# Two decoder layers: strips of 32 for the 96+32 expert group, the two last groups in sequence, and the last group's weights in halves

**Profile.** How to read it: one execution, slowest core, us unless ns; L and a number is a source line. 1 busy time by engine, 2 the same in 40 slices (tenths; PEclk the granted TensorE clock), 3 DMA queues, 4 the chain that set the end, 5 groups by cost and what they waited for, 6 DMA issues and landing times.

```text
span 704.7 us, 9416 instructions
## 1 busy us (share of the span) xinstructions
PE 678.4 (96%) x3422; PEld 334.7 (47%) x3422; DVE 305.7 (43%) x793; ACT 164.5 (23%) x401; POOL 68.8 (10%) x94
## 2 busy tenths in 40 slices
PE   6999999899999999999999999999999999999996
PEld 3477545635444433344345855545544444243432
DVE  2268663644552222232252976456454233122233
ACT  2014442212211111111221054241211122011222
POOL 1046203000000000000010661210000000000000
PEclk9999999999999999999999999999999999999999
DMA  8990394289999999989999308833999999999893
GB/s 336 436 418 30 148 400 180 75 338 392 402 424 425 425 427 423 397 340 422 372 424 428 153 0 328 330 108 129 420 393 400 429 422 426 424 424 387 352 423 123
DMA packets 26624, 234.92 MB, mean 333 GB/s; under 512 B 2960, under 2 KB 3600, under 8 KB 5456
## 3 DMA queue, kind: packets, MB, share of 16 engines
q1 hardware_dynamic: 26576, 234.29, 80.8%
HBM read 233.23 MB, written 1.05 MB: 332 GB/s over the span
## 4 chain that ended last, share of the span: by engine, by line
PE 88%; DMA 5%; DVE 4%; issue 1%; SPq 1%; ACT 1%; DVEq 0%
PE bank L764 27%; PE bank L793 13%; PE bank L639 8%; PE bank L736 7%; PE bank L538 7%; PE bank L805 6%; PE bank L552 6%; PE bank L566 4%; DMA ring<-experts 3%; DMA ring<-w_in 2%; PE bank L778 1%; PE bank L622 1%; PE bank L754 1%; PE bank L780 1%; PE bank L608 1%
## 5 line engine op out<-in xcount | busy, mean ns | idle before, releaser
L764 PE MATMUL bank<-ring,tokens 128*64 128x512 f32 (+1 forms) x736 | 159.8, 597 | 0.0
L1368 DVE TENSOR_SCALAR slot_home<-bank 128x256 fp32r<-128x256 f32 x26 | 11.0, 425 | 189.8 <-PE bank L780 189.8
L793 PE MATMUL bank<-ring,act_turned 128*64 128x512 f32 (+1 forms) x368 | 81.7, 599 | 0.9 <-ACT act_turned L1647 0.9
L764 PEld LDWEIGHTS bank<-ring,tokens 128*64 128x64 f32 (+1 forms) x736 | 42.7, 125 | 83.6 <-issue 83.5
L764 PE MATMUL bank<-gate_up_slot,tokens 128*64 128x512 f32 (+1 forms) x160 | 70.7, 595 | 0.0
L764 PE MATMUL bank<-slot,tokens 128*64 128x512 f32 (+1 forms) x160 | 70.7, 595 | 0.0
L1647 ACT COPY act_turned<-bank 128x256 f32<-128x256 f32 x26 | 9.7, 373 | 258.6 <-PE bank L780 258.6
L736 PE MATMUL bank<-selection,token_parts 128*128 128x256 f32 x448 | 65.8, 292 | 0.0
L736 PEld LDWEIGHTS bank<-selection,token_parts 128*128 128x128 f32 x448 | 56.6, 190 | 18.2 <-issue 18.0
L639 PE MATMUL bank<-area,hT 128*128 128x512 f32 x128 | 59.8, 605 | 0.2
L538 PE MATMUL bank<-ring,hT 128*128 128x512 f32 x128 | 56.3, 595 | 2.2 <-DMA ring<-w_in 2.1
(11 more groups left out here) (265 smaller groups left out, 832.0 us busy)
## 6 DMA issues: line engine op xcount, KB each, us to landing
ring<-experts SPq DMA_DIRECT2D x76, 1024.0 KB, 12.9
ring<-experts SPq DMA_DIRECT2D x28, 2048.0 KB, 18.1
ring<-w_in SPq DMA_DIRECT2D x15, 1152.0 KB, 15.8
gate_up_slot<-experts SPq DMA_DIRECT2D x8, 2048.0 KB, 16.9
slot<-experts SPq DMA_DIRECT2D x8, 2048.0 KB, 16.2
slot<-experts SPq DMA_DIRECT2D x14, 1024.0 KB, 12.3
hT<-experts SPq DMA_DIRECT2D x10, 1024.0 KB, 11.4
area<-w_out SPq DMA_DIRECT2D x2, 4096.0 KB, 30.3
```

The lines of the kernel that those rows point to most:

```text
L764: mm = pe.matmul(bank[0][c:c + w, :], xT[:, p.par, k, p.off + c:p.off + c + w], up_w[slot_of(j)][:, k * 2 * FF:(k + 1) * 2 * FF], start=False,
L793: mm = pe.matmul(bank[1 + h][c:c + w, :], ag[:, k, c:c + w], down_w[slot_of(j)][:, k * D + h * 512:k * D + h * 512 + 512], start=(k == 0), ...
L1368: dve.tensor_scalar(home[:, :], bank[2][:, 0:SEQ], 0.0, None, ALU.is_gt).then_inc(home_ok.sem, 1)
```

**Timings so far.**

- time, median of 3: 709.29 us (707.64 to 710.87)
- profiled execution: 706.55 us, its span 704.7 us
- TensorE busy: 678.4 us (96%)
- VectorE, ScalarE, GpSimd busy: 305.7 (43%), 164.5 (23%), 68.8 (10%) us
- DMA: 234.92 MB, mean 333 GB/s
- granted TensorE clock: 0.999

**Reference program.**

```python
x = x + mix(rms_norm(x) @ w_in[l]) @ w_out[l]
h = rms_norm(x)
top_val, top_idx = lax.top_k(h @ router_w + router_b, 4)
gates = softmax(top_val)
# for each expert e among a token's four:
gu = h @ w_gate_up[e] + b_gate_up[e]          # 1024 -> 512
gate, up = minimum(gu[:256], 7), clip(gu[256:], -7, 7)
act = (up + 1) * gate * sigmoid(1.702 * gate)
x = x + gates[e] * (act @ w_down[e] + b_down[e])   # 256 -> 1024
```

**Modification.** Pieces of an expert's places are as wide as the narrowest expert of its group, so group 8 has four of 32 in place of 64 + 32 + 32; the other groups stay as they were. The second last group is turned, multiplied by its down weights and combined ahead of the last group's gate/up products. For the last group, gate/up weights come as four first halves (k 0 to 3) and then four second halves, and down weights likewise (h 0, then h 1), each with its own wait; the down weights are laid out by halves of the output for that. The down loads of the second last group are issued ahead of the last group's gate/up loads.

```diff
--- before.py
+++ after.py
@@ -73,7 +73,8 @@
         s0 = sum(len(w) for w in LAYOUT[:n])
         self.members = range(s0, s0 + len(self.widths))
         self.spans = [(s, sum(self.widths[:i]), self.widths[i]) for i, s in enumerate(self.members)]
-        self.tiles = [(s, c + a, min(w - a, 64)) for s, c, w in self.spans for a in range(0, w, 64)]
+        self.strip = min(self.widths)
+        self.tiles = [(s, c + a, self.strip) for s, c, w in self.spans for a in range(0, w, self.strip)]
         self.alike, self.w, self.e0 = len(set(self.widths)) == 1, self.widths[0], s0
         self.batch, self.first, self.off = n // 2, n % 2 == 0, n % 2 * P
         self.par = self.batch % 2
@@ -272,6 +274,7 @@
         loads = [sum(slot_of(s) == n for s in range(E)) for n in range(RING)]
         up_in = [counter(f"gate_up_slot{n}_landed", max(up_mark(j) for j in range(E) if slot_of(j) == n)) for n in range(RING)]
         down_in = [counter(f"down_slot{n}_landed", 16 * loads[n]) for n in range(RING)]
+        last_up_in, last_down_in = counter("last_group_up_first_halves", 64), counter("last_group_down_first_halves", 64)
         ms_ok = counter("squares_summed", 5)
         rstd_ok = counter("rstd_ready", 4)
         rstd_mid = counter("rstd_half", 5)
@@ -411,6 +414,12 @@
                 def load_down(j, e):
                     sp_.dma_start(down_w[slot_of(j)], one(experts, l * E + e)[:, GU:SLOT]).then_inc(down_in[slot_of(j)].sem, 16)
 
+                def load_last(j, e, first, of, done):
+                    for c, n in ((0, GU // 2), (GU // 2, GU // 2)) if of is up_w else ((0, D), (D, D)):
+                        if (c == 0) == first:
+                            at = c if of is up_w else GU + c
+                            sp_.dma_start(of[slot_of(j)][:, c:c + n], one(experts, l * E + e)[:, at:at + n]).then_inc(done.sem, 16)
+
                 load_up(0, expert(0))
                 load_down(0, expert(0))
                 load_up(4, expert(4))
@@ -436,6 +445,11 @@
                     for j in free_up:
                         ids_of[j] = expert(j)
                     free_down = [j for j in range(RING, E) if group_of[j - RING].n == g - 1]
+                    if g == GROUPS - 3:
+                        sp_.wait_ge(*dn_ps.at(l, 2 * g))
+                        for j in free_down:
+                            load_down(j, ids_of[j])
+                        free_down = []
                     in_parts = [j for j in free_up if up_pieces(j) == 2]
                     if in_parts:
                         sp_.wait_ge(*gu_half.at(l, g + 1))
@@ -443,6 +457,12 @@
                         load_up_part(j, ids_of[j], 0)
                     if free_up:
                         sp_.wait_ge(*gu_ps.at(l, g + 1))
+                    if g == GROUPS - 3:
+                        for j in free_up:
+                            load_last(j, ids_of[j], True, up_w, last_up_in)
+                        for j in free_up:
+                            load_last(j, ids_of[j], False, up_w, up_in[slot_of(j)])
+                        free_up = []
                     for j in free_up:
                         if j in in_parts:
                             load_up_part(j, ids_of[j], 1)
@@ -450,8 +470,14 @@
                             load_up(j, ids_of[j])
                     if free_down:
                         sp_.wait_ge(*dn_ps.at(l, 2 * g))
-                    for j in free_down:
-                        load_down(j, ids_of[j])
+                    if g == GROUPS - 2:
+                        for j in free_down:
+                            load_last(j, ids_of[j], True, down_w, last_down_in)
+                        for j in free_down:
+                            load_last(j, ids_of[j], False, down_w, down_in[slot_of(j)])
+                    else:
+                        for j in free_down:
+                            load_down(j, ids_of[j])
 
 
                 def load_job(j):
@@ -749,8 +775,11 @@
                     elif p.first:
                         pe.wait_ge(*xT_dve.at(l, 2 * p.batch + 2))
                         pe.wait_ge(*xT_act.at(l, 2 * p.batch + 2))
-                    for j in p.members:
-                        pe.wait_ge(*up_in[slot_of(j)].at(l, up_mark(j)))
+                    if p.n == GROUPS - 1:
+                        pe.wait_ge(*last_up_in.at(l, 64))
+                    else:
+                        for j in p.members:
+                            pe.wait_ge(*up_in[slot_of(j)].at(l, up_mark(j)))
                     pe.matmul(bank[0][:, :], pick[0:3 * E, :], b_rows[0:3 * E, :], start=True, stop=False,
                               skip_group_check=True)
                     for k in range(KD):
@@ -758,6 +787,9 @@
                             pe.wait_ge(*xT_dve.at(l, 2 * p.batch + k // 4 + 1))
                         if by_k and k == 4:
                             pe.wait_ge(*xT_act.at(l, 2 * p.batch + 2))
+                        if p.n == GROUPS - 1 and k == KD // 2:
+                            for j in p.members:
+                                pe.wait_ge(*up_in[slot_of(j)].at(l, up_mark(j)))
                         if p.n == 0 and k == 5:
                             ranks_by_place()
                         for j, c, w in p.tiles:
@@ -783,15 +815,18 @@
                 def down(p):
 
                     pe.wait_ge(*ag_ok.at(l, p.n + 1))
-                    for j in p.members:
-                        pe.wait_ge(*down_in[slot_of(j)].at(l, 16 * (load_of(j) + 1)))
+                    if p.n == GROUPS - 1:
+                        pe.wait_ge(*last_down_in.at(l, 64))
                     for h in range(2):
+                        if h or p.n < GROUPS - 1:
+                            for j in p.members:
+                                pe.wait_ge(*down_in[slot_of(j)].at(l, 16 * (load_of(j) + 1)))
                         if h:
                             pe.wait_ge(*gc_ok.at(l, p.n + 1))
                         for k in range(2):
                             for j, c, w in p.tiles:
                                 mm = pe.matmul(bank[1 + h][c:c + w, :], ag[:, k, c:c + w],
-                                               down_w[slot_of(j)][:, k * D + h * 512:k * D + h * 512 + 512],
+                                               down_w[slot_of(j)][:, h * D + k * 512:h * D + k * 512 + 512],
                                                start=(k == 0), stop=(k == 1), skip_group_check=True)
                         mm.then_inc(dn_ps.sem, 1)
 
@@ -877,10 +912,12 @@
 
                 alone(pe, *list_ok.at(l, LIST_STEPS))
                 number, seen = entry(pe, 0, JOBS), entry(pe, 1, DEPTH * JOBS)
-                group_turn(group[GROUPS - 1], group[GROUPS - 2])
-                turn(group[GROUPS - 1])
-                down(group[GROUPS - 1])
-                combine(group[GROUPS - 1])
+                for p in group[GROUPS - 2:]:
+                    if p.n == GROUPS - 1:
+                        gate_up(p)
+                    turn(p)
+                    down(p)
+                    combine(p)
 
                 def gather_job(j, c):
 
@@ -931,7 +968,7 @@
                         if h:
                             pe.wait_ge(*job_gc.at(n, 1))
                         for k in range(2):
-                            mm = pe.matmul(bank[1 + h][:, :], ag[:, k, :], down_w[JOB_SLOT][:, k * D + h * 512:k * D + h * 512 + 512],
+                            mm = pe.matmul(bank[1 + h][:, :], ag[:, k, :], down_w[JOB_SLOT][:, h * D + k * 512:h * D + k * 512 + 512],
                                            start=(k == 0), stop=(k == 1))
                         mm.then_inc(job_dn.sem, 1)
                     for h in range(2):
@@ -1493,9 +1530,11 @@
                         dve.scalar_tensor_tensor(y_lo[h][:, :], bank[1 + h][:, :], gcol[:, 0:1], y_hi[:, h * 512:h * 512 + 512],
                                                  ALU.mult, ALU.subtract).then_inc(job_lo.sem, 1)
 
-                group_turn(group[GROUPS - 1], group[GROUPS - 2])
-                homes(group[GROUPS - 1])
-                down_rest(group[GROUPS - 1])
+                for p in group[GROUPS - 2:]:
+                    if p.n == GROUPS - 1:
+                        swiglu(p, False)
+                    homes(p)
+                    down_rest(p)
 
                 def another_job(j):
                     spread_job(j, select_job(j))
@@ -1714,9 +1753,11 @@
                         act.activation(y_hi[:, h * 512:h * 512 + 512], bank[1 + h][:, :], ACT.Copy, scale=gcol[:, 0:1]
                                        ).then_inc(job_hi.sem, 1)
 
-                group_turn(group[GROUPS - 1], group[GROUPS - 2])
-                turned_out(group[GROUPS - 1])
-                down_out(group[GROUPS - 1])
+                for p in group[GROUPS - 2:]:
+                    if p.n == GROUPS - 1:
+                        tanh(p)
+                    turned_out(p)
+                    down_out(p)
 
                 def another_job(j):
```

(2 more changed lines are left out.)

**After the run.** Faster: a run takes 1.6% less time than it did.

The kernel after takes 698.32 us (median of 4 runs, 695.84 to 699.07), the kernel before 708.68 us beside it (4 runs); the ratio is 0.9839, with a 95% interval from 0.9814 to 0.9865. It is faster by 10.4 us by the medians and by 1.6% by the ratio; the two profiled executions (706.55 and 695.84 us) differ by 10.7 us.

The account below looks back on a forecast made before the run. The prediction had TensorE busy nearly all the time, with weight transfers almost as tight and setting the pace near each layer's end. It summed 709.3 - 8.5 (second layer) - 4.5 (first layer) = 696.3 us, range 691.5 to 701.0.

Parts of the forecast that it names:

- The price of the strips: The 96+32 group's gate/up and down products: strips of 32 remove about 13.3 us of TensorE work per layer, 26.6 in all.
- Only part reaches the end: End of each layer: transfers set the pace; earlier products free buffers earlier and close the hole, 3 to 4 us per layer.
- 390 to 440 GB/s: Second layer's transfers: their rate up to about 689 us, with one real hole, 59 GB/s in the slice from 651 us.
- The halves and the order: Last two groups: give the rest; half the down products are done when the last weights land; some 3 us of SwiGLU exposed.
- the way to slower that the prediction named: Both layers: transfers gain nothing, the new order exposes SwiGLU and turn, 3 us each, 715 us; chance of slower 0.02.
- The second layer, predicted 8.5 us: Second layer's end: last down products at 684 us instead of 693.15, second half waiting a little; about 8.5 us off.
- The first layer, predicted 4.5 us: First layer's end: the next projection's w_in, 22 us of transfer, comes too late; only closed holes count, about 4.5 us.

**Why the time fell by 10 to 11 us and not by 13.**

The change cuts the 96+32 group into four strips of 32, finishes the second last group ahead of the last one's gate/up products, and loads the last group's weights in halves. The main cause of the gain is that the strips take 13.25 us of TensorE's work out of each layer (gate/up products 15.95 to 7.07 us, down products 8.01 to 3.64). The main cause that less than half of those 26.5 us arrives is the stream of weights, which the kernel now waits for. When 3.9 MB of down weights were left out of each layer's loads, the kernel after fell further, from 698.32 to 691.84 us; the kernel before did not move (709.27 beside 709.41). Even so only 17.6 of the 26.5 us arrived; in the rest the trace shows a last SwiGLU that nothing covers, 2.2 us per layer, and matmuls at a low clock. The strips alone gave 704.82 us, and the new order and halves on top of them 6.5 us more.

**The price of the strips.** The prediction took 9.0 + 4.3 us per layer from groups of four experts in the trace of before. That held to 0.1 us. The Trainium skill, "TensorE: Matmul & The Clock Gate", "Part 3: Packing small matmuls — row/col tiling", says that products of few output columns, each placed in its own group of columns, run at the same time. The trace agrees for four strips of 32; the pieces of 64, 32 and 32 that stood there before took over twice the time for the same 128 columns.

**Only part reaches the end.** The prediction said that the transfers set the pace near the end of a layer and that earlier products could close only a hole in them, worth 3 to 4 us per layer. In the second layer this was right. The hole closed, and within that layer (counted from the start of its projection) the last packet of weights ended 3.5 us earlier: at 691.1 less 357.1 us before, at 683.0 less 352.5 after. Of the other 2.6 of the second layer's 6.1 us, 2.0 come from products that stand nearer to that landing and 0.6 from the final stores, which took less time behind the last instruction; why they did is open. The prediction's 390 to 440 GB/s for the transfers left out the slices of 365 and 360 GB/s beside the hole, which changes nothing in its sum.

**The halves and the order.** The prediction gave them the rest of the gain, together. With strips and order but whole loads the kernel took 706.52 us, so the halves are worth 8.2 us there. Without the strips, order and halves cost 6.5 us (715.90 beside 709.41). That is the way to slower that the prediction named, at 715 us: a last SwiGLU that nothing covers, when the products are late and the weights are not. It took 3 us per layer for SwiGLU and the transpose behind it; the traces show a wait for SwiGLU of 2.2 us in each. Strips and halves in the old order were not run, so what the order adds to the halves is not shown.

**The second layer, predicted 8.5 us, measured 6.1.** This term of the sum was too large. The prediction let the last down products start at 684 us instead of 693.15, with their second half waiting a little for its weights, and put nothing for TensorE's clock. Counted from the start of the layer, as above, they came 6.8 us earlier and not 9.15. In the profiled execution the granted clock falls to 1.2 GHz twice behind the new waits. Half of the last gate/up products took 5.37 us, where 3.5 is half of their former 7.00, and the down products took 5.03 instead of 3.69: 3.2 us in all. Of that, about 1.5 us lie on the path, by an estimate from the trace. At full clock the down products would have started 1.9 us earlier, at 679.9 us, but their second half would still have waited for the last weights, which ended at 683.0; they would have ended at 685.2 instead of 686.8. By the same estimate another 1.5 us were missing even at full clock: the down products would have started 0.5 us later than forecast, and their second half would have waited 1.5 us, where the sum left 0.65 (9.15 less 8.5). The final stores gave 0.6 back.

That a long idle wait brings the low clock on was shown with the strips alone: in the second layer a wait of 8.4 us, then products of 9.67 us. With small products of no use in the wait they took 7.00 us, and the kernel fell from 704.82 to 701.13 us. The Trainium skill, "TensorE: Matmul & The Clock Gate", "Loop structure matters more than you think", describes a loop whose wait for DMA drops the clock to its lower level; the traces agree, with clocks of 0.50 and 1.00 in the same stretch of these two kernels. For the short waits of the kernel after, the cause is only argued. In its second layer waits of 2.0 and 2.2 us stood around clocks of 0.78, 0.79 and 0.64; in its first layer waits of 1.7, 2.2 and 1.4 us left the clock at 1.00. With fewer weights to load the clock fell behind the wait for SwiGLU alone, and the down products took 5.38 us. So part of this cost comes with the exposed SwiGLU and not with the stream.

**The first layer, predicted 4.5 us, measured 6.2 in the traces.** The prediction let the weights of the next layer's projection, `w_in`, come too late for its products, so that only closed holes would count. This step failed. The projection behind the first layer took 14.00 us in both kernels and waited for no weights. The first two `w_in` loads were issued at 332.78 us instead of 345.25, and filled the stream where it had been at 283 GB/s (341 to 347 us before). It is the new order that frees their slots: with the strips alone the same loads were issued at 343.97 us. So the first layer kept all that its tail had gained. The 4.5 also did not follow from the prediction's own 3 to 4 us per layer for the holes.

The 6.2 are 4.63 us between the two traces' projections and 1.6 us that the profiled execution of after had lost at 90 us, at half clock, in attention products that the change does not touch. The kernel before with fewer weights had the same low stretch there, so the change is not its cause. That loss is why the traces differ by 10.7 us and not by 6.2 + 6.1.

The two errors have opposite signs, 2.4 us too much and 1.7 too little, and neither the low clock nor the `w_in` loads were foreseen. That the sum came out near, 696.3 us predicted and 698.32 measured, is in part luck. The profiled execution was also the fastest of the four: the others took 2.4 to 3.2 us more at mean clocks of 0.986 to 0.990, where it had 0.991, and they left no trace that would show where.

**What to carry to other kernels.**

When one engine is freed beside a stream that is nearly saturated, sum the bytes still to come and ask where the last one lands; the gain ends near there, however much work was taken away. Then shorten what must stand behind that landing: split the last loads so that products run on the first halves, and do other work in the wait. Price a long idle wait on TensorE at more than its length, since here the products behind 8.4 us of it took 1.2 and 2.7 us longer. To learn which of two resources sets the time, take bytes out of both versions, as was done here.

**What the runs showed of the hardware.**

Pieces of mixed width do not share the array as equal ones do. The 8 gate/up pieces of k took 15.95 us with 64, 32 and 32 columns, 7.07 with four times 32 columns and 7.09 with twice 64 columns, all at a granted clock of 1.00. The trace of the kernel before shows how: for one k the two matmuls of the 64-column piece start at 602.26 and 602.75 us, those of both 32-column pieces together at 603.27 and 603.72, and the next k's at 604.25. The two narrow pieces run side by side, and the wide one runs by itself. A change of width takes 0.52 us from start to start, where in the group of two 64-column pieces the matmuls follow each other at 0.43 us.

A wait of 8.4 us cost 2.7 us more behind it in one layer and 1.2 in the other, in the same execution of the kernel with strips alone. The low clock lasted longer and fell on more of the work where it cost more: 0.50 in 668 to 676 us and 0.79 in 676 to 680, with products from 672.35 us; in the other layer 0.51 in 326 to 330 us, 0.63 in 330 to 334 and 1.00 from there, with products from 330.55. What sets its length was not tried.

Seven of the eight profiled executions had a stretch at half clock near 90 us; that of the kernel before had none, but that of the kernel before with fewer weights did (0.77 in 88 to 92 us, 0.81 in 92 to 96). What brings it on there stays open.
